# A decoder layer on eight cores: the second forget unit leaves the first stage, and the last x tile is normalised by VectorE

### Which function is being tuned?

```python
# D_MODEL = 2048, SEQ = 1024, 4 retention heads (dk 128, dv 256), 8 HGRN2 heads (dk = dv = 128)
mod = silu(c) @ w_ada + b_ada
shift, scale, gate = jnp.split(mod, 3, axis=-1)
h = _layernorm_noaffine(x) * (1.0 + scale) + shift
rq, rk, rv, rg, hq, hf, hi, hg = jnp.split(h @ w_in, SPLIT_POINTS, axis=-1)
ret = _rmsnorm(_retention(rotary(rq) * RET_DK ** -0.5, rotary(rk), rv)) * silu(rg)
hgo = _rmsnorm(_hgrn2(hq, hf, hi, lb)) * hg_norm_w * silu(hg)     # f = lb + (1 - lb) sigmoid(hf)
y = jnp.concatenate([ret, hgo], -1) @ w_out
x = _layernorm_noaffine(ALPHA * x + gate * y) * ln_w + ln_b
```

### What was edited?

The second forget unit has no step in the first stage any more. All of its eight steps stand in `hq 0` and H1, one ahead of the own-row pair of every second step (n = 1, 3, 5, 7 of each). `early_values(k)` follows `first_forget(k)` for each k, and begins at k = 0. `part`, its copies and its semaphores are gone, and the first `ada_in` buffer is used for all blocks. Four side jobs and the work that feeds them stand one step later. The last x tile is normalised by VectorE behind its own statistics, with a semaphore of its own, and ScalarE makes each rstd one tile sooner.

```diff
 H1 = UNIT_NO["hf", 1]
-PART_STEPS = 3
-PART_AT = {(UNIT_NO["hq", 0], 2): 3, (UNIT_NO["hq", 0], 4): 4, (UNIT_NO["hq", 0], 6): 5, (H1, 3): 6, (H1, 7): 7}
+H1_AT = {(u, n): 4 * i + n // 2 for i, u in enumerate((UNIT_NO["hq", 0], H1)) for n in range(1, STEPS, 2)}
...
-    if u == H1 or (u, kp) in PART_AT:
-        return (H1, PART_AT[u, kp]) if (u, kp) in PART_AT else None
+    if u == H1 or (u, kp) in H1_AT:
+        return (H1, H1_AT[u, kp]) if (u, kp) in H1_AT else None
     return (u, kp) if UNIT[u][2] is not None else None
...
-FRONT_RING = []
-for _kp in range(STEPS):
-    FRONT_RING.append([("all", 0, _kp)])
-    if _kp < PART_STEPS:
-        FRONT_RING[-1].append(("all", H1, _kp))
-    elif _kp < 2 * PART_STEPS:
-        FRONT_RING[-1] += [("early", 0, 2 * (_kp - PART_STEPS) + i) for i in range(2)]
-    else:
-        FRONT_RING[-1].append(("early", 0, _kp))
-EARLY_AT = {NK // 2 - 2 + i: [2 * i, 2 * i + 1] for i in range(2 * PART_STEPS)}
-EARLY_AT.update({k: [k] for k in range(4 * PART_STEPS, NK)})
-
+FRONT_RING = [[("all", 0, kp), ("early", 0, kp)] for kp in range(STEPS)]
...
-    last = {0: 4 * PART_STEPS - 1, **{b: BLOCKS for b in range(1, ABUFS)},
+    last = {**{b: BLOCKS for b in range(ABUFS)},
...
-        (0, 3, ("scores0",)), (0, 5, ("scores1", "hg_state")), (0, 7, ("hg_o",)), (1, 4, ("mix",))):
+        (0, 4, ("scores0",)), (0, 6, ("scores1", "hg_state")), (0, 7, ("hg_o",)), (1, 4, ("mix",))):
...
         def turn_x(t):
-            pe.wait_ge(x_normed, t + 1)
+            if t < NT - 1:
+                pe.wait_ge(x_normed, t + 1)
+            else:
+                pe.wait_ge(last_x_normed, 1)
...
-                elif (u, kp) == (H1, PART_STEPS):
-                    pe.wait_ge(part_placed, b + 1)
...
         for k in range(NK):
             first_forget(k)
-            if k < 2 * PART_STEPS:
-                second_forget(k)
-            for early in EARLY_AT.get(k, ()):
-                early_values(early)
+            early_values(k)
...
         x_rstd(0)
+        x_rstd(1)
         for t in range(NT):
-            if t < NT - 1:
-                x_rstd(t + 1)
+            if t < NT - 2:
+                x_rstd(t + 2)
...
-                if k == 2 * PART_STEPS:
-                    for b, bank in enumerate((own, sc0, sc1, aux)):
-                        act.wait_ge(part_done, b + 1)
-                        fn(part[:, b, :], bank[:], ACT.Copy).then_inc(part_read, 1)
...
                 elif n == 1:
+                    copy_hq(0)
+                elif n == 2:
                     level_exps(0)
-                    copy_hq(0)
-                elif n == 6:
+                elif n == 7:
                     copy_state("hg_state", 0)
...
         make_bounds()
+        dve.wait_ge(x_rstd_ready, NT)
+        ts(x_in[NT - 1][:], x_in[NT - 1][:], stats[:, 2 * NT - 2:2 * NT - 1], stats[:, 2 * NT - 1:2 * NT], ALU.subtract,
+           ALU.mult).then_inc(last_x_normed, 1)
...
                 if n == 0:
                     read_early()
-                    place_part()
...
-                if n == 0:
+                if n == 1:
                     level_args(0)
-                elif n in (1, 2):
+                if n in (1, 2):
                     copy_keys(0, 2 * n - 2)
                     copy_keys(0, 2 * n - 1)
-                elif n == 3:
+                elif n == 4:
                     select_scores(0, 0)
-                elif n == 5:
+                elif n == 6:
                     select_scores(0, 1)
...
-        for t in range(NT):
+        for t in range(NT - 1):
             x_norm(t)
```

More of the change, by code:

```diff
@@ L260 @@
 _rg2 = [("own", LAST_OWN - 1, _kp) for _kp in range(STEPS)]
-_released = [step for steps in FRONT_RING for step in (steps if len(steps) < 3 else (steps[1], steps[0], steps[2]))]
-for _step in (_released + [step for step in RING_STEPS[FRONT_STEPS:] if step not in _rg2] + _rg2[:STEPS // 2] + LATE_OWN[:XE_SLOTS]
+for _step in ([step for step in RING_STEPS if step not in _rg2] + _rg2[:STEPS // 2] + LATE_OWN[:XE_SLOTS]
               + _rg2[STEPS // 2:] + LATE_OWN[XE_SLOTS:] + [("out", 0, j) for j in range(len(OUT_ORDER))]):
@@ L267 @@
                       or _kind in ("all", "early", "also") and _n == STEPS - 1
-                      or _kind == "own" and _u not in ALSO and _n == STEPS - 1
-                      or _step == ("all", H1, PART_STEPS - 1))
+                      or _kind == "own" and _u not in ALSO and _n == STEPS - 1)
         USED_NO[_step] = None if _ends_bank or _kind in ("wa", "wb") else 1 + sum(v is not None for v in USED_NO.values())
@@ L512, in hymba_layer @@
     smalls = place("smalls", A0 + (ABUFS + 1) * 8 * KB, [P, P])[0]
-    part = place("part", A0, [P, 4, 512])[0]
     k_of = (v_buf, k_late)
@@ L532, in hymba_layer @@
         sem("set_up"), sem("x_stats"), sem("x_normed"), sem("x_turned"), sem("x_placed"))
-    x_rstd_ready = sem("x_rstd_ready")
+    x_rstd_ready, last_x_normed = sem("x_rstd_ready"), sem("last_x_normed")
     smalls_turned, smalls_placed = sem("smalls_turned"), sem("smalls_placed")
@@ L539, in hymba_layer @@
     h_made, h_ready = sem("h_made"), sem("h_ready")
-    part_done, part_read, part_placed = sem("part_done"), sem("part_read"), sem("part_placed")
     w_loaded = [sem(f"w_loaded{i}") for i in range(OUT_RING + XE_SLOTS)]
@@ L690, in ring_load @@
                     sp.wait_ge(w_used, USED_NO[before])
-                elif before == ("all", H1, PART_STEPS - 1):
-                    sp.wait_ge(part_done, 4)
                 elif b_kind == "all":
@@ L881, in early_values @@
                 if k == 0:
-                    pe.wait_ge(part_read, b + 1)
+                    pe.wait_ge(cond_placed, b + 1)
                 for ti in range(2 if b < 3 else 1):
@@ L1713, in read_early @@
                                       bank[:, 0:tiles * W].rearrange("p (t n) -> p t n", t=tiles)).then_inc(early_read, 1)
[L1715 to L1718, removed]
         def read_banks(u, dst):
```

### What does the profiler show before the change?

The page is one execution under the profiler, slowest core; times in us unless marked ns, Lnnn a source line. Parts: engine busy times, 40 slices in busy tenths (PEclk is TensorE's granted clock), DMA queues, the critical chain, the costliest instruction groups (busy, mean ns, idle before and its releaser), DMA issues. The chain is left out here.

```text
span 864.4 us, 12813 instructions; the slowest of 8 cores (854.8 to 864.4 us)
## 1 busy us (share of the span) xinstructions
PE 804.3 (93%) x5009; PEld 725.8 (84%) x5009; DVE 552.4 (64%) x825; ACT 393.9 (46%) x664; POOL 200.3 (23%) x207
## 2 busy tenths in 40 slices
PE   2659999996899999999999999999999999999993
PEld 2648899985799988999888999999998888887882
DVE  4969999566547644237532284455738668774888
ACT  3744544664265312363214633225346556653771
POOL 3510421013202400006000052364110623220340
PEclk9978888988989999999999999999999999999887
DMA  9999999266556535454435444465476465543992
GB/s 274 340 321 333 342 321 302 70 151 175 137 137 154 121 99 135 118 138 112 110 84 137 110 121 112 110 159 126 109 195 185 142 177 169 173 129 89 275 319 97
DMA packets 75372, 149.22 MB, mean 173 GB/s; under 512 B 7448, under 2 KB 24176, under 8 KB 69808
## 3 DMA queue, kind: packets, MB, share of 16 engines
q1 hardware_dynamic: 74368, 146.99, 60.8%
q0 software_dynamic: 224, 1.31, 0.4%
q10 hardware_dynamic: 720, 0.10, 0.1%
HBM read 147.33 MB, written 1.05 MB: 172 GB/s over the span
## 5 line engine op out<-in xcount | busy, mean ns | idle before, releaser
L1663 DVE TENSOR_TENSOR w_low<-w_raw,w_high 128x512 fp32r<-128x512 f32 x229 | 177.2, 807 | 172.0 <-ACT w_high L1217 171.3
L1217 ACT ACTIVATE w_high<-w_raw 128x512 fp32r<-128x512 f32 x242 | 147.1, 627 | 244.4 <-DMA w_raw<-w_pack 243.0
L774 PE MATMUL main<-w_high,h_hi 128*128 128x256 f32 x640 | 183.3, 286 | 0.1
L774 PE MATMUL main<-w_high,h_lo 128*128 128x256 f32 x640 | 181.8, 284 | 0.0
L774 PE MATMUL main<-w_low,h_hi 128*128 128x256 f32 x640 | 181.8, 284 | 0.0
L774 PEld LDWEIGHTS main<-w_high,h_hi 128*128 128x128 f32 x640 | 123.6, 193 | 0.5
L774 PEld LDWEIGHTS main<-w_low,h_hi 128*128 128x128 f32 x640 | 123.7, 193 | 0.3
L774 PEld LDWEIGHTS main<-w_high,h_lo 128*128 128x128 f32 x640 | 123.6, 193 | 0.0
L774 PE MATMUL main<-h_hi,w_high 128*128 128x512 f32 x232 | 95.5, 411 | 7.4 <-DVE h_lo L1672 7.4
L774 PE MATMUL main<-h_lo,w_high 128*128 128x512 f32 x232 | 94.2, 406 | 0.0
L774 PE MATMUL main<-h_hi,w_low 128*128 128x512 f32 x232 | 94.1, 406 | 0.0
(11 more groups left out here) (361 smaller groups left out, 1683.1 us busy)
## 6 DMA issues: line engine op xcount, KB each, us to landing
w_raw<-w_pack SPq DMA_DIRECT2D x224, 256.0 KB, 4.5
ada_in<-w_mod SPq DMA_DIRECT2D x20, 1024.0 KB, 12.8
w_raw<-w_gate SPq DMA_DIRECT2D x64, 256.0 KB, 4.7
x_in<-w_mod SPq DMA_DIRECT2D x12, 1024.0 KB, 11.6
ew_raw<-w_out SPq DMA_DIRECT2D x33, 256.0 KB, 9.3
x_in<-x SPq DMA_DIRECT2D x8, 1024.0 KB, 17.7
x_raw<-x SPq DMA_DIRECT2D x16, 448.0 KB, 5.4
w_raw<-w_out SPq DMA_DIRECT2D x18, 256.0 KB, 10.2
```

The lines of the kernel that those rows point to most:

```text
L774: return nc.tensor.matmul(*a, skip_group_check=True, **k)
L1217: fn(high_of(step), raw_of(step), ACT.Copy).then_inc(w_hi_ready, 1)
L1663: tt(low_of(step), raw_of(step), high_of(step).bitcast(F32), ALU.subtract).then_inc(w_lo_ready["dve"], 1)
```

### How long did it take before?

| | |
|---|---|
| time, three runs | 868.7 us median (865.99, 884.07, 868.7) |
| the profiled execution | 866.21 us, span of the slowest core 864.4 us |
| spans of the eight cores | 854.8 to 864.4 us, granted clock 0.949 to 0.958 |
| TensorE busy (matmul, weight load) | 804.3 us (93%), 725.8 us (84%) |
| VectorE, ScalarE, GpSimd busy | 552.4 us (64%), 393.9 us (46%), 200.3 us (23%) |
| DMA | 149.22 MB, mean 173 GB/s |

### What happened to the run time?

The kernel needs nearly the same time, 0.37% more.

Over 20 runs each, the changed kernel took 869.14 us and the kernel before 866.06 us (medians); the ratio is 1.0037, 95% interval 1.0028 to 1.0047. So it is slower by 3 us. The profiled execution took 868.53 us.

A forecast was written before the change was run, and what follows sets the result against it. It took TensorE, DMA queues and VectorE as nearly in balance up to 169 us, then TensorE with gaps. 17.5 - 9 - 4.5 = +4 us, less perhaps 2 us for a better clock, gave 870.5 us, range 863 to 878 us.

The forecast's parts named there:

- Three resources in balance in the first stage: Up to 169 us TensorE, the DMA queues and VectorE are all nearly full; TensorE is busy 38.75 of the first 39.00 us.
- The last slice of h: In the first stage, the last slice of normalised input would be ready near 154.7 us instead of 157.0 us.
- the stage's end: The first stage would end near 160.5 us, 9 us sooner.
- 2.3 us off for the fewer loads: In the first stage, 0.75 MB less to load at 329 GB/s would save 2.3 us.
- Why the stage ends sooner: Without the 72 matmuls, the first stage's TensorE work would take 5.8 us per slice, under the slices' pace of 6.7 us.
- The moved work at 17.5 us: The 72 matmuls of three forget-unit steps would add 17.5 us of TensorE work to the later stage.
- The wait for turned keys stays: In the later stage, TensorE's 4.7 us wait would remain, since no forget-unit step stands between those two turns.
- Filling 4.5 of 9.4 idle us: In the later stage, the moved matmuls would fill perhaps 4.5 of TensorE's 9.4 idle us.
- The credit for a better clock, 2 us: Where TensorE pauses, a better granted clock would give back perhaps 2 us.
- The sum: Over the whole kernel, 17.5 - 9 - 4.5 = +4 us, less perhaps 2 us for the clock: about 870.5 us.

### Why was the prediction right in its sum and wrong in several of its steps?

**The main cause.** What makes the changed kernel slower is not the moved matmuls but the level work of the first head pair (VectorE's level arguments, ScalarE's exponentials of them and GpSimd's products), which the change puts one step later: TensorE waits 5.4 us for it ahead of the first scores and then runs at a lower clock for some us. On a chip with a granted clock of 0.98 the changed kernel was 0.85% slower (0.62 to 1.07%); with the two lines of level work back in their old places, and all else of the change kept, it was level with the kernel before (+0.03%, -0.11 to +0.17%), so these lines cost about 7 us. The rest of the change cancels there: the first stage is over 5.8 us sooner, and the next stage is 6.3 us longer. That the level work is the main cause on the chip of the main result too is argued from its wait, which is the same there. On that chip TensorE of core 2 began 2.1 us sooner, the first stage became 8.4 us shorter with 16.65 us less TensorE work, and the next stage, with the 5.4 us wait in it, 13.6 us longer with 15.9 us more: +3.1 us.

**Three resources in balance in the first stage: right.** With the moved work gone TensorE's idle time there rose from 1.3 to 9.5 us, behind the low part of h, while VectorE stayed busy 100.63 of 105.00 us. The last slice of h, the normalised input, was forecast at 154.7 us and came at 153.2 us; the stage's end was forecast at 160.5 us and came at 158.9 us. The forecast took 2.3 us off for the fewer loads and nothing for the last x tile on VectorE. Of 2.9 us on the third chip 1.9 us came without the x tile's change (that run was on the second chip) and 1.0 us with it (0.3 us where it was the only change): the x tile was the term left out.

**Why the stage ends sooner: the step was wrong in its reason.** The prediction spread TensorE's work evenly over 16 slices and let the stage end sooner because 17.5 to 19.5 us of it left. With 60 of the 72 matmuls left out of the kernel before, and nothing else changed, the time did not move (+0.07%, -0.13 to +0.27%). They stood in the first 39 us, which VectorE and the loads pace; the end was set by the later 70 us, where the values, begun only at the seventh slice, kept TensorE busy 69.60 of 70.20 us. What is left as the reason is that the values now begin at the first slice, which they can since the second forget unit no longer holds their banks; no run separates the two. An average over the stage hid that its halves had different limits.

**The moved work at 17.5 us: right within 10%.** It was 16.65 us where it left and 15.9 us where it arrived.

**The wait for turned keys stays: wrong.** It fell from 4.7 to 0.8 us. TensorE now has a step of the forget unit ahead of those turns, which is the likely reason; the prediction looked only between the two turns, not at what stands before both.

**Filling 4.5 of 9.4 idle us: too much, for a reason not seen.** It was 2.3 us. The waits that were known shrank by more than was hoped (turned keys by 3.9 us, the own-row bank by 1.7 us, and the 2.2 us for a low part went), but a new wait of 5.4 us arose for the level products, which the prediction had no term for. With only the two lines of level work put back, the idle time of this stage was 2.0 us instead of the 8.8 us of the kernel before on that chip: 6.8 us filled. The new wait can be read from the diff: VectorE's level arguments move behind the first step and ScalarE's exponentials behind the second, while the scores that need them move by one step as well; that looks neutral. It isn't. On the chip of the main result (means of the eight cores) the stage now begins 9.6 us sooner, but the level arguments begin 2.1 us later than before, at 201.7 us, and the products end at 219.7 us, as late as before (219.2 us). TensorE comes to the first scores some 5 us before that. With the two lines back (on the third chip) the arguments begin 7.8 us sooner than in the changed kernel there and the products end 7.0 us sooner. Leaving 60 of the moved matmuls out of the next stage instead gave back only some 4 us of their 13.8 us: what is held there is held by this chain.

**The credit for a better clock, 2 us: mostly not there.** The mean clock rose from about 0.954 to 0.962, but all matmuls of core 2 together took 803.1 instead of 804.3 us, 1.2 us less. Behind the 5.4 us wait the clock falls again: 14 matmuls took 3.31 us behind it, 1.83 us where the wait was 0.5 us. The kernel before had such a fall too, behind its wait for turned keys (0.50 from 212 to 216 us on core 2).

**The sum: right partly by luck.** The measured lengths hold what the clock gave. Against them, too much filling (2.2 us) and the credit (2 us) made the forecast too low, while the moved work counted 1.6 us too dear and the stage's end 1.5 us too late made it too high; on core 2 that turned the +2 us of the sum into +3.1 us. Errors of some 3 to 4 us each way nearly cancelled. The forecast of 870.5 us also started from 868.7 us, the median of three executions, which 20 executions put at 866.06 us; so it lies 1.4 us above the measured 869.14 us although its step was too small.

**What stays open.** That the first stage's matmuls are free was measured at a high clock; at the 0.81 of the first chip TensorE's work fills these 39 us to the last 0.3 us, and taking the matmuls out was not tried there. That the sooner values set the stage's end was not tried by itself. The level work was not put back on the chip of the main result. Its wait is the same there, 5.4 us, with matmuls at half pace behind it, so the changed kernel without it would probably be faster than the kernel before on that chip; that is argued and not shown. The x tile on VectorE alone measured +0.24% (-0.15 to +0.63%), which decides nothing; its trace shows TensorE's first stage over 1.4 us sooner.

### What carries over to other kernels?

Work of the bottleneck engine is nearly free where another engine or the loads pace a stretch, and costs up to its full length elsewhere, less what it fills of idle time. Ask this of each half of a stage and not of its average: take the work out and see whether the end moves. When a step is shifted together with the job that needs it, follow the whole chain between them over all engines, and look when the chain starts; here the matmuls were the visible part of the change and two lines of small vector work the expensive one.

### What did the runs show of the hardware that was not expected?

The same kernel had a granted clock of 0.81 in its densest stretch on one chip and 1.00 on another, and the size of the effect of one change differed by more than a factor of two between them (+0.37% and +0.85%).

A wait of some 2 us can be followed by the lower clock, or not. On core 2 of the third chip, with the level work put back, 14 matmuls of scores took 2.57 us soon after a wait of 2.1 us; in the kernel before, at the same place after a wait of 2.2 us, they took 1.86 us.

When an operation of GpSimd and one of VectorE overlap, the one that started later gets longer. In the first stage of the changed kernel (46 to 160 us, all eight cores) 47 reductions of 2048 columns on VectorE started about 0.05 us behind a low part of GpSimd: they took 3.38 us, and the low parts 1.28 us. Another 17 had already begun when the low part started: they kept the 2.34 us that a reduction takes alone, and the low parts took 1.43 to 3.02 us. Two reductions of core 2, the first behind a low part and the second alone:

```profile
49.18 1.27 POOL L2180 TENSOR_TENSOR w_low<-w_raw,w_high 128x512 fp32r<-128x512 f32 x1 [6.94 <-ACT w_high L1181]
49.22 3.38 DVE L1603 CUSTOM_DVE_ANT_0 ada_in<-ada_in,cond_bc,smalls_t 128x2048 f32<-128x2048 f32 x1
...
53.66 2.34 DVE L1603 CUSTOM_DVE_ANT_0 ada_in<-ada_in,cond_bc,smalls_t 128x2048 f32<-128x2048 f32 x1
```

The last x tile of the kernel before is of the second kind. GpSimd began it at 42.28 us, during this reduction, and took 3.89 us where the others took 2.05 us:

```profile
41.90 2.35 DVE L1642 CUSTOM_DVE_ANT_0 ada_in<-ada_in,cond_bc,smalls_t 128x2048 f32<-128x2048 f32 x1
```
